# A hybrid encoder step: the w_o rows and the up stage's first operands asked for on GpSimd's DMA queue

## What was changed

The eight w_o rows move from SyncE's program in the attention stage to GpSimd's, and the up stage's first two operand loads (each in two parts) from SyncE's program in the projection to GpSimd's. On GpSimd row k of w_o is asked for only when row k-2 has landed. The first operands get semaphores of their own, so the later loads into the same buffers count from zero.

```diff
@@ attention, SyncE @@
-                w = io["w_o"][0].rearrange("(k p) n -> k p n", p=P)
...
-                    if s.i == len(tiles) - 1:
-                        sp.wait_ge(turned, keys_turn_of[STREAMS - 1, 1] + 2)
-                        for k in range(4):
-                            sp.dma_start(ahead.w_o[:, k], w[k]).then_inc(ahead.w_o_in[k], 16)
                     if s.i == len(tiles):
                         sp.wait_ge(sc_mm, place[STEP - 1] + 1)
...
                             sp.dma_start(ahead.source[:, i], scr["o"][i]).then_inc(ahead.source_in[i], 16)
-                        for k in range(4, KD):
-                            sp.dma_start(ahead.w_o[:, k], w[k]).then_inc(ahead.w_o_in[k], 16)
@@ attention, GpSimd @@
+                w = io["w_o"][0].rearrange("(k p) n -> k p n", p=P)
+                pool.wait_ge(turned, keys_turn_of[STREAMS - 1, 1] + 2)
+                for k in range(KD):
+                    if k == 4:
+                        pool.wait_ge(sc_mm, place[STEP - 1] + 1)
+                    if k >= 2:
+                        pool.wait_ge(ahead.w_o_in[k - 2], 16)
+                    pool.dma_start(ahead.w_o[:, k], w[k]).then_inc(ahead.w_o_in[k], 16)
@@ projection, SyncE @@
-                def load_up_operands(i):
-                    for j in range(2):
-                        sp.wait_ge(h_st[j], 16 * 3)
-                    src = scr["h2"][0:6].rearrange("t p l i c -> p t l i c")
-                    for l in range(2):
-                        sp.dma_start(ahead.up_ops[i][:, :, l].bitcast(F32), src[:, :, l, i]).then_inc(ahead.up_ops_in[i], 16)
...
-                    if 12 <= t < 14:
-                        load_up_operands(t % 2)
@@ projection, GpSimd @@
+                def load_up_operands(i):
+                    for j in range(2):
+                        pool.wait_ge(h_st[j], 16 * 3)
+                    src = scr["h2"][0:6].rearrange("t p l i c -> p t l i c")
+                    pool.wait_ge(wlo_ok, KD)
+                    for l in range(2):
+                        pool.dma_start(ahead.up_ops[i][:, :, l].bitcast(F32), src[:, :, l, i]).then_inc(ahead.up_ops_first[i], 16)
+
                 for t in range(TILES):
                     pool.wait_ge(var, t + 1)
                     nc.gpsimd.tensor_tensor(stat[:, t % 2, 2:3], stat[:, t % 2, 1:2], expo[:], ALU.pow).then_inc(rstd, 1)
+                    if t in (10, 12):
+                        load_up_operands(t // 2 - 5)
@@ projection, TensorE @@
-                pe.wait_ge(ahead.up_ops_in[0], 32)
+                pe.wait_ge(ahead.up_ops_first[0], 32)
@@ up stage, TensorE @@
-                            pe.wait_ge(ops_in[i], 32 * (q // CHUNKS + 1))
+                            if q == 0 and i < 2:
+                                pe.wait_ge(ahead.up_ops_first[i], 32)
+                            else:
+                                pe.wait_ge(ops_in[i], 32 * (q // CHUNKS + (i >= 2)))
```

More of the change, by code:

```diff
@@ L2100, in __init__ @@
         self.up_raw_in = [[sem(f"up_raw{x}{e}") for e in range(2)] for x in range(2)]
-        self.up_ops_in = [sem(f"up_ops{i}") for i in range(7)]
+        self.up_ops_in, self.up_ops_first = [sem(f"up_ops{i}") for i in range(7)], [sem(f"up_ops_first{i}") for i in range(2)]
         self.up_whi, self.up_wlo, self.up_mm = sem("up_whi"), sem("up_wlo"), sem("up_mm")
```

## What the kernel has to compute

```python
def cross_attn(h, k, v, w_q, w_o):
    B, S, _ = h.shape
    q = (h @ w_q).reshape(B, S, MEM_HEADS, MEM_HEAD_DIM)
    s = jnp.einsum('bshd,bnhd->bhsn', q, k).astype(jnp.float32) * (MEM_HEAD_DIM ** -0.5)
    p = jax.nn.softmax(s, axis=-1).astype(v.dtype)
    o = jnp.einsum('bhsn,bnhd->bshd', p, v).reshape(B, S, MEM_HEADS * MEM_HEAD_DIM)
    return o @ w_o
...
    x = x + cross_attn(rmsnorm(x, g_xattn), mk, mv, w_q, w_o)
    hm = rmsnorm(x, g_mlp)
    x = x + jnp.square(jax.nn.relu(hm @ w_up)) @ w_down
```

## Where the time went without the edit

| | us |
|---|---|
| kernel before, median of 3 runs | 2825.08 |
| lowest, highest | 2824.36, 2825.71 |
| profiled execution, its own time | 2829.32 |
| its span | 2827.5 |
| PE (TensorE matmul) busy | 2658.8 (94%) |
| DVE (VectorE) busy | 1429.4 (51%) |
| ACT (ScalarE) busy | 986.3 (35%) |
| POOL (GpSimd) busy | 91.3 (3%) |

### Profiler output for the unedited kernel

The page is one execution under the profiler, slowest core; times in us unless marked ns, Lnnn a source line. Parts: engine busy times, 40 slices in busy tenths (PEclk is TensorE's granted clock), DMA queues, the critical chain, the costliest instruction groups (busy, mean ns, idle before and its releaser), DMA issues. The chain is left out here.

```text
span 2827.5 us, 36176 instructions
## 1 busy us (share of the span) xinstructions
PE 2658.8 (94%) x14103; PEld 2331.7 (82%) x14103; DVE 1429.4 (51%) x2275; ACT 986.3 (35%) x1816; POOL 91.3 (3%) x197
## 2 busy tenths in 40 slices
PE   7998896999899899799799999999989999999998
PEld 7887564888789877588699999999978888888887
DVE  5873472432411455366576666667744444544444
ACT  4331222332322344343365555656632112221211
POOL 0003000000000000000000000000000000000001
PEclk9999998999999999899999999999999999999999
DMA  5444985344443544478954574384373333633222
GB/s 164 126 137 134 263 214 159 135 175 168 143 155 94 183 133 144 162 289 289 324 174 140 166 235 136 120 268 145 117 249 90 105 90 105 208 93 96 79 82 67
DMA packets 374773, 449.49 MB, mean 159 GB/s; under 512 B 83789, under 2 KB 315533, under 8 KB 372236
## 3 DMA queue, kind: packets, MB, share of 16 engines
q1 hardware_dynamic: 349852, 424.85, 47.1%
q0 software_dynamic: 4736, 13.11, 1.5%
q10 hardware_dynamic: 20016, 9.21, 1.1%
HBM read 295.16 MB, written 151.94 MB: 158 GB/s over the span
## 5 line engine op out<-in xcount | busy, mean ns | idle before, releaser
L2906 DVE TENSOR_TENSOR s_xs<-s_xs,s_ps_acc 128x1024 f32<-128x1024 f32 x136 | 165.9, 1221 | 390.1 <-PE s_ps_acc L83 390.1
L81 PE MATMUL banks<-s_ops,s_w 128*128 128x384 f32 (+1 forms) x960 | 314.0, 327 | 11.7 <-DVE s_part L2620 8.0
L82 PE MATMUL banks<-s_ops,s_w 128*128 128x384 f32 (+1 forms) x960 | 313.3, 326 | 0.0
L83 PE MATMUL banks<-s_ops,s_w 128*128 128x384 f32 (+1 forms) x960 | 313.2, 326 | 0.0
L81 PE MATMUL s_ps_acc<-s_w,s_a_halves 128*128 128x512 f32 x728 | 283.8, 390 | 0.0
L83 PE MATMUL s_ps_acc<-s_w,s_a_halves 128*128 128x512 f32 x728 | 283.7, 390 | 0.0
L82 PE MATMUL s_ps_acc<-s_w,s_a_halves 128*128 128x512 f32 x728 | 283.7, 390 | 0.0
L81 PEld LDWEIGHTS banks<-s_ops,s_w 128*128 128x128 f32 x960 | 180.7, 188 | 13.5 <-issue 11.5
L82 PEld LDWEIGHTS banks<-s_ops,s_w 128*128 128x128 f32 x960 | 180.8, 188 | 0.0
L83 PEld LDWEIGHTS banks<-s_ops,s_w 128*128 128x128 f32 x960 | 180.7, 188 | 0.0
L82 PEld LDWEIGHTS s_ps_acc<-s_w,s_a_halves 128*128 128x128 f32 x728 | 137.0, 188 | 28.6
(11 more groups left out here) (406 smaller groups left out, 5973.0 us busy)
## 6 DMA issues: line engine op xcount, KB each, us to landing
ahead_up_raw<-in_w_up_dram SPq DMA_DIRECT2D x96, 512.0 KB, 5.0
ahead_down_raw<-in_w_down_dram SPq DMA_DIRECT2D x64, 512.0 KB, 3.7
scr_h<-s_hs SPq DMA_DIRECT2D x16, 1792.0 KB, 7.2
scr_a<-s_c SPq DMA_DIRECT2D x32, 768.0 KB, 4.3
s_a<-scr_a SPq DMA_DIRECT2D x48, 512.0 KB, 5.0
s_x<-in_x_prompt_dram SPq DMA_DIRECT2D x32, 512.0 KB, 4.8
s_ops<-scr_h SPq DMA_DIRECT2D x20, 768.0 KB, 10.4
scr_a<-s_c SPq DMA_DIRECT2D x16, 640.0 KB, 3.2
```

Source lines behind the costliest of these rows:

```text
L81: nc.tensor.matmul(out, w_hi, x_hi, start=first, stop=False, skip_group_check=onto)
L82: nc.tensor.matmul(out, w_hi, x_lo, start=False, stop=False, skip_group_check=onto)
L83: return nc.tensor.matmul(out, w_lo, x_hi, start=False, stop=last, skip_group_check=onto)
L2906: nc.vector.tensor_tensor(xs[:, slot], xs[:, slot], acc[:, u.bank(e)].rearrange("p a n -> p (a n)"), ALU.add).then_inc(sum_ok, 1)
```

## A guess before measuring

TensorE at attention's end was taken as bound by stores, not arithmetic. Terms: -7 us (waits) + 0.5 (overlap) - 3.3 (projection operands), about -10 us: 2815 us, range 2809 to 2822.

## Measured

About level: a run takes 0.33% less time than it did.

| | before | after |
|---|---|---|
| median us (8 runs of each) | 2825.39 | 2817.02 |
| lowest, highest | 2820.76, 2830.02 | 2811.45, 2821.42 |
| span of the profiled execution | 2827.5 | 2816.6 |
| POOL busy, us | 91.3 | 98.7 |

The ratio is 0.9967, with a 95% interval of 0.9957 to 0.9978: a gain of 9.3 us by the ratio, 6.2 to 12.1 us by its interval, and 8.4 us between the medians.

A forecast was written before the change was run, and what follows sets the result against it.

The forecast's parts named there:

- the main mechanism: End of attention: TensorE waits for ScalarE, ScalarE for stores behind w_o rows; 11.7 us idle, gain there priced at 7 us.
- The two waits: End of attention: TensorE idles of 3.19 and 8.48 us, forecast to leave 1 and 3.5 us.
- the price of the overlap: Attention's busy steps: w_o rows now overlap them, their stores have some slack; 0.5 us charged.
- the 6.5 forecast for this stage: End of attention: gain of 7 us from shorter waits, less 0.5 us for rows overlapping busy steps.
- Four pairs at 6.3 us each: W_o rows on GpSimd from 1111.3 us, two in flight: 25 us, landing about 1137, before the last four stores.
- 3.3 us for the operands: Projection: operands asked for earlier and elsewhere leave nothing of TensorE's 3.35 us wait for the last source tile's halves.
- The power on GpSimd: Projection: GpSimd's power work isn't delayed, as its two issues fit between tiles; no time charged.
- The way to a slower kernel: Busy steps: w_o rows over 25 us slow stores; ten hold TensorE 2 us longer each, 2835 us; slower 0.05.

## Afterwards

### Why the prediction was right, and which terms were not

The kernel was forecast at 2815 us, 10 us faster, and took 2817.02 against 2825.39. The direction and the main mechanism held. The terms of the sum did not all hold.

**The main cause: the w_o rows no longer move while attention's last stores do.** The forecast said that TensorE waits there for ScalarE's output copies, and these for stores that share their time with w_o. With the w_o rows alone moved to GpSimd's queue the kernel took 2814.7 and, on another chip, 2818.9 us, 7.6 to 8.5 us faster by the ratios (0.9973 and 0.9970); the whole change gave 9.3 and, on the chip of the second number, 7.6 us, so the rows carry all of the gain that can be measured. The two waits went from 3.19 and 8.48 us to 0.50 and 3.42 in the profile of the change, where 1 and 3.5 had been forecast; a third, of 0.69 us, went too.

**It is the time of asking, not the queue.** The forecast had the rows "ahead of the stores on the same queue". With the rows on GpSimd's queue but asked for at the old times, four and four together, the kernel took 2825.8 us (ratio 1.0002, 0.9991 to 1.0013), and ScalarE waited 5.26 and 9.09 us for its stores, against 5.31 and 9.26 before. The queue alone brings nothing here. GpSimd's program is idle in this stage and issued the first row at 1110 us, where SyncE, in program order with its stores, came to it at 1132.8. Whether SyncE's own queue would serve as well, with the rows placed earlier in its program, no run shows. The Trainium skill, page "DMA: Bandwidth & Descriptors", section "Queues, rings and completion order", says that each DMA engine takes turns between the queues it has work for, one packet at a time; by that rule a small store shares the engines with a big load wherever that is queued, and the 5.26 us agree with the sharing. Why the store came no sooner on a queue without the rows than behind them (5.26 against 5.31 us), no run here isolates.

**A term with a spread: the price of the overlap, put at 0.5 us.** The last two rows can still meet the first stores after the stream scores, 64 matmuls of 11.5 us in all. The wait ahead of the third group of output blocks, 2.06 us before, was 3.26 and 2.10 us in two profiles of the change, and 2.51 and 3.37 us with the w_o rows alone moved; so the price was between nothing and 1.3 us. With all eight rows asked for at once this wait stayed at 2.07 us and the stage took 35.4 us, but the kernel took 2816.1 us (0.9975, 0.9966 to 0.9985), no faster than the change beyond what can be measured.

**A term that the forecast lacked: TensorE's clock, with a spread as large as the gain.** In the first profile of the change the waits shrank by 7.2 us (14.4 to 7.2: 2.06, 3.19, 0.69 and 8.48 before, and 3.26, 0.50 and 3.42 after) and the stage by only 4.8, for the same matmuls were busy for 26.8 us instead of 24.3, with the granted clock at 0.80 and not 0.85. But that isn't a cost of the change: with the rows at the old times on GpSimd's queue the busy time was 26.9 us at 0.79, and with the w_o rows alone moved it was 22.8 us in one execution and 26.7 in another. Nor does the wait in front set it alone: behind the 3.26 and 3.37 us the output blocks ran at 0.50, behind waits of 2.06 to 2.10 us at 0.69 in four profiles and at 1.00 in a fifth, and behind 2.51 us at 1.00. What the change moves is the idle time: 19.8 to 21.1 us in the three profiles with the rows at the old times, 12.8 to 13.8 in the four with the rows asked for early in pairs. That is 6.0 to 8.2 us, around the 6.5 forecast for this stage.

**The rows landed earlier than forecast.** Four pairs at 6.3 us each were to take 25 us. A row landed in a median of 4.7 us when only two were under way, and the last was asked for 16.7 us after the first, so that the eight took some 21 us (an estimate from these two).

**The step that failed as a term of the time: 3.3 us for the operands.** In the profile the wait of 3.35 us for the last source tile did go. But with the operands alone moved the kernel took 2823.3 us, ratio 0.9998 (0.9989 to 1.0007), and on one chip the whole change and the w_o rows alone took 2817.9 and 2818.9 us. Two things in the profiles speak against counting it in full. The wait is not fixed: with the operands still on SyncE's queue and w_o moved, it was 1.21 us in one execution and none in the other. And it can come back elsewhere: with the operands asked for on GpSimd's queue at the old times it was gone too, but TensorE waited 10.43 us for the first weights of the up stage and not 7.99, and the projection took 219.6 us against 219.7. Why the wait was 3.35 us in the one profile of the kernel before, and whether a part of the gain is there within the interval (up to 3.1 us), stays open.

**The power on GpSimd was not delayed,** as forecast: its two issues of each operand load took 1.7 us, between tiles 11.8 us apart, and VectorE's 17 waits for the power add up to 11.3 us in the projection, as before.

**The way to a slower kernel did not come.** It had ten stores of busy steps holding TensorE 2 us each. Even with the eight rows in one burst the held stores (5.73 and 2.41 us) fell under 11.5 us of stream scores, which need no output copy.

### What to carry to other kernels

When a short store frees a buffer that the busy engine needs, look at what bulk load runs in those microseconds, and start that load under work that needs no store; another queue at the same time did nothing (2825.8 against 2825.4 us). Gains of two stages shouldn't be added without asking which later wait takes them back, and a wait that one execution shows should be priced by its spread: this one was 3.35, 1.21 and nothing. Compare idle time and busy time of a stage apart: here the idle time told the change from the kernel before in every profile, while the busy time moved by up to 4 us between executions of the same code with the granted clock.

### What the runs showed of the hardware

- ScalarE waited 5.31 us for a 128 KB store beside 2 MB of loads, and 9.26 us beside 3 MB, with all on one queue; with the w_o rows on another queue the waits were 5.26 and 9.09 us (1 MB of the 3 still on the store's own). Over the whole kernel such a store lands in a median of 1.9 us.
- The end of attention, the same matmuls in eight profiles, took TensorE 22.7 to 26.9 us of busy time, with the granted clock between 0.91 and 0.79. Two profiles of one kernel gave 22.8 and 26.7 us.
- GpSimd issued a 512 KB load of 4 KB runs in 0.53 us and a 768 KB operand load of 1 KB runs in 0.86; SyncE took 0.44 and 0.46.
